# A two-layer decoder trunk on one core: 512-column moving operands for the second mixer's queries and keys, another bank for the compressor's scores, and half rows at the stage boundaries

**Profile.** One profiled execution on the slowest core, in us unless ns is written; L12 is line 12 of the kernel. 1 busy time (PEld: TensorE's weight loads), 2 busy tenths in 40 slices (PEclk: granted clock), 3 DMA queues, 4 the chain that ended last, 5 costly groups with the idle time before them and its releaser, 6 DMA issues.

```text
span 670.4 us, 10260 instructions
## 1 busy us (share of the span) xinstructions
PE 655.1 (98%) x3730; PEld 549.3 (82%) x3732; DVE 459.7 (69%) x621; ACT 381.7 (57%) x547; POOL 156.9 (23%) x123
## 2 busy tenths in 40 slices
PE   8999999899999999999999999999999999999996
PEld 5888877668688888888887999777788888888885
DVE  5597766786678787876457645576786878786632
ACT  6646444674666767675335533575476767676320
POOL 0321310000024443432001000481113444444000
PEclk9999989999999999999999999999999999999999
DMA  8976633005164535455653663302445363634701
GB/s 324 394 261 249 238 126 126 0 3 189 63 251 139 237 143 232 152 225 194 255 198 107 251 236 141 126 1 92 160 165 227 140 234 141 245 133 186 251 0 63
DMA packets 18651, 115.61 MB, mean 172 GB/s; under 512 B 2591, under 2 KB 3133, under 8 KB 5693
## 3 DMA queue, kind: packets, MB, share of 16 engines
q1 hardware_dynamic: 17469, 111.52, 45.0%
q10 hardware_dynamic: 1152, 3.67, 1.5%
HBM read 114.14 MB, written 1.05 MB: 172 GB/s over the span
## 4 chain that ended last, share of the span: by engine, by line
PE 89%; DVE 3%; ACT 2%; issue 2%; DMA 1%; POOL 1%; SPq 0%; DVEq 0%; POOLq 0%; ACTq 0%
PE ps L1719 22%; PE ps L1276 13%; PE ps L1278 13%; PE ps L1277 13%; PE ps L1721 11%; PE ps L1318 4%; DMA raw<-in_weights 1%; PE ps L1770 1%; PE ps L1498 1%; PE ps L1618 1%; PE ps L1759 1%; PE ps L1271 1%; PE ps L1476 1%; POOL rstd L1185 1%; PE ps L1544 1%
## 5 line engine op out<-in xcount | busy, mean ns | idle before, releaser
L704 DVE TENSOR_TENSOR wlo<-raw,whi 128x2048 fp32r<-128x2048 f32 x99 | 225.7, 2311 | 65.4 <-ACT whi L364 65.4
L364 ACT CAST whi<-raw 128x2048 fp32r<-128x2048 f32 x99 | 186.1, 1918 | 72.1 <-PE ps L1278 65.0
L1719 PE MATMUL ps<-xpair,whi 128*128 128x512 f32 x640 | 222.1, 393 | 0.0
L1721 PE MATMUL ps<-xpair,wlo 128*128 128x256 f32 x640 | 178.2, 279 | 0.0
L1719 PEld LDWEIGHTS ps<-xpair,whi 128*128 128x128 f32 x640 | 119.8, 187 | 27.0
L1721 PEld LDWEIGHTS ps<-xpair,wlo 128*128 128x128 f32 x640 | 120.6, 188 | 0.0
L1231 POOL TENSOR_TENSOR hidf<-act_g,conv 128x512 f32<-128x512 f32 x22 | 74.0, 3364 | 83.8 <-ACT act_g L608 83.8
L1276 PE MATMUL ps<-whi,xpair 128*128 128x512 f32 x168 | 68.3, 406 | 1.0 <-DVE pcm L936 0.8
L1278 PE MATMUL ps<-whi,hid_lo 128*128 128x512 f32 x176 | 68.5, 389 | 0.0
L1277 PE MATMUL ps<-wlo,hid_hi 128*128 128x512 f32 x176 | 68.5, 389 | 0.0
L1276 PE MATMUL ps<-whi,hid_hi 128*128 128x512 f32 x176 | 68.5, 389 | 0.0
(11 more groups left out here) (193 smaller groups left out, 973.4 us busy)
## 6 DMA issues: line engine op xcount, KB each, us to landing
raw<-in_weights SPq DMA_DIRECT2D x101, 1024.0 KB, 5.0
c_gpost<-in_gpost ACTq DMA_DIRECT2D x4, 512.0 KB, 4.9
raw<-in_weights SPq DMA_DIRECT2D x3, 512.0 KB, 8.3
c_gpre<-in_gpre ACTq DMA_DIRECT2D x3, 512.0 KB, 4.1
h<-in_x SPq DMA_DIRECT2D x2, 512.0 KB, 5.4
out<-h SPq DMA_DIRECT2D x4, 256.0 KB, 2.0
raw<-in_weights SPq DMA_DIRECT2D x2, 256.0 KB, 5.7
t<-in_masks SPq DMA_DIRECT2D x1, 512.0 KB, 12.6
```

What stands on the lines that cost most here:

```text
L364: act.copy(whi[:, slot, :], raw[:, slot, :]).then_inc(hi_done, 1)
L704: dve.tensor_tensor(wlo[:, slot, :], raw[:, slot, :], whi[:, slot, :].bitcast(F32), ALU.subtract).then_inc(lo_done, 1)
L1719: pe.matmul(ps[:, b0 + m, :], whi[:, slot, cols], xpair[:, kt].rearrange("p a c -> p (a c)"), start=kt == 0, stop=kt == KT - 1, skip_group ...
L1721: ins = pe.matmul(ps[:, b0 + m, 0:SEQ], wlo[:, slot, cols], xhi[:, kt, :], start=False, stop=kt == KT - 1, skip_group_check=True)
```

**Starting point.**

- Median of 3 runs: 671.26 us (669.39 to 671.41)
- The profiled execution: 672.15 us
- Its span (first to last instruction): 670.4 us
- Granted TensorE clock, mean: 0.994 of full speed
- Busy: PE, PEld, DVE, ACT, POOL: 98%, 82%, 69%, 57%, 23%
- HBM read: 114.14 MB, 172 GB/s over the span
- Chain that ended last: PE 89%, DVE 3%, ACT 2%, issue 2%, DMA 1%, POOL 1%
- Most costly on the chain: L1719 (FFN up, high) 22%, L1276 to L1278 13% each, L1721 11%

**Task.**

```python
h = x
for layer in range(DEPTH):                       # DEPTH = 2
    y = rmsnorm(h, norm_g[layer, 0])
    y = even_mixer(y, ...) if layer % 2 == 0 else odd_mixer(y, ...)
    h = h + rmsnorm(y, norm_g[layer, 1])
    y = conv_ffn(rmsnorm(h, norm_g[layer, 2]), ffn_w_up[layer], ...)
    h = h + rmsnorm(y, norm_g[layer, 3])
```

**Patch.** Three parts. In the second mixer, `channel_blocks` uses one matmul of 512 moving columns (high weights by high and low activations) and one of 256 (low weights by high activations); each block has a whole bank, the low half of it is copied by ACT to `xn` and added by DVE; chunks alternate between banks 0 to 3 and 4 to 7, and the values of chunk 5 go to banks 6 and 7. The compressor's scores go to bank 5, and the waits ahead of chunk 6 move. At the boundaries the first half row of tile 0 is multiplied by its gain ahead of the mean, the first two transposes go to another bank with a copy and a signal of their own, the first square writes PSUM, the order of out0's last blocks changes, and in out1 a slot is handed back one block later without a wait.

```diff
--- before.py
+++ after.py
@@ -288,6 +289,11 @@
 UP_BANK = (2, 6)
+LEAD = 2
+
+def lead_rows(p):
+
+    return ps[:, T_BANK[p] + 3, 0:LEAD * P].rearrange("p (k c) -> p k c", c=P)
@@ -403,7 +409,8 @@
             act.wait_ge(post_h, 2 * ((p - 1) * TT + t) + c + 1)
-            act.activation(xn[:, t, colhalf(c)], h[:, t, colhalf(c)], ACT.Square, scale=D ** -0.5,
+            spare = xn[:, t, colhalf(c)] if t or c else ps[:, T_BANK[p], :]
+            act.activation(spare, h[:, t, colhalf(c)], ACT.Square, scale=D ** -0.5,
                            accum_out=meanh[:, 0, t, c:c + 1]).then_inc(pre_sq, 1)
@@ -422,9 +429,14 @@
         for c in range(2):
+            k0 = 0
+            if t == 0 and c == 0:
+                k0 = LEAD
+                act.wait_ge(lead_tr, p)
+                act.copy(xhi[:, 0:LEAD, 0:P], lead_rows(p)).then_inc(lead_hi, 1)
             act.wait_ge(pre_tr, 2 * (p * TT + t) + c + 1)
-            act.copy(xhi[:, 4 * c:4 * c + 4, t * P:(t + 1) * P],
-                     ps[:, T_BANK[p] + 2 * t + c, :].rearrange("p (k c) -> p k c", c=P)).then_inc(pre_hi, 1)
+            act.copy(xhi[:, 4 * c + k0:4 * c + 4, t * P:(t + 1) * P],
+                     ps[:, T_BANK[p] + 2 * t + c, k0 * P:].rearrange("p (k c) -> p k c", c=P)).then_inc(pre_hi, 1)
@@ -677,10 +689,16 @@
                         sb_log(1, hd)
+                act.wait_ge(unit_used, ODD_END["unit", c])
                 if c in (0, 5):
-                    act.wait_ge(unit_used, ODD_END["unit", c])
+                    bank = 6 if c == 5 else 0
                     act.copy(vbuf[:, :, (c // 5) * BLK:(c // 5 + 1) * BLK],
-                             ps[:, 2 * (c % 2):2 * (c % 2) + 2, :]).then_inc(in_free_act, 1)
+                             ps[:, bank:bank + 2, :]).then_inc(in_free_act, 1)
+                else:
+                    for pair in range(2):
+                        b0 = 4 * (c % 2) + 2 * pair
+                        act.mul(xn[:, c % 2, pair * BLK:(pair + 1) * BLK].rearrange("p (m c) -> p m c", c=SEQ),
+                                ps[:, b0:b0 + 2, SEQ:2 * SEQ], SCALE if c % 2 else 1.0).then_inc(qk_copy, 1)
@@ -725,21 +743,37 @@
+    def pre_gain(p):
+
+        dve.wait_ge(gpre_in, 16 * p)
+        dve.wait_ge(post_h, 2 * (p - 1) * TT + 1)
+        dve.tensor_tensor(xn[:, 0, 0:BLK], h[:, 0, 0:BLK], c_gpre[:, 0:BLK], ALU.mult).then_inc(pre_hg, 1)
+
     def pre_normed(p, t):
-        dve.wait_ge(gpre_in, 16 * p)
         dve.wait_ge(pre_rstd, p * TT + t + 1)
         for c in range(2):
-            dve.scalar_tensor_tensor(xn[:, t, colhalf(c)], h[:, t, colhalf(c)], rstd[:, 0, t:t + 1],
-                                     c_gpre[:, colhalf(c)], ALU.mult, ALU.mult).then_inc(pre_xn, 1)
+            if t == 0 and c == 0:
+                dve.wait_ge(pre_hg, p)
+                ins = dve.tensor_scalar(xn[:, 0, 0:BLK], xn[:, 0, 0:BLK], rstd[:, 0, 0:1], None, ALU.mult)
+            else:
+                ins = dve.scalar_tensor_tensor(xn[:, t, colhalf(c)], h[:, t, colhalf(c)], rstd[:, 0, t:t + 1],
+                                               c_gpre[:, colhalf(c)], ALU.mult, ALU.mult)
+            ins.then_inc(pre_xn, 1)
...
         for c in range(2):
+            k0 = 0
+            if t == 0 and c == 0:
+                k0 = LEAD
+                dve.wait_ge(lead_hi, p)
+                dve.tensor_tensor(xlo[:, 0:LEAD, tok], lead_rows(p), xhi[:, 0:LEAD, tok].bitcast(F32),
+                                  ALU.subtract)
             dve.wait_ge(pre_hi, normed_until(p, t) + c + 1)
-            dve.tensor_tensor(xlo[:, 4 * c:4 * c + 4, tok],
-                              ps[:, T_BANK[p] + 2 * t + c, :].rearrange("p (k c) -> p k c", c=P),
-                              xhi[:, 4 * c:4 * c + 4, tok].bitcast(F32), ALU.subtract).then_inc(pre_lo, 1)
+            dve.tensor_tensor(xlo[:, 4 * c + k0:4 * c + 4, tok],
+                              ps[:, T_BANK[p] + 2 * t + c, k0 * P:].rearrange("p (k c) -> p k c", c=P),
+                              xhi[:, 4 * c + k0:4 * c + 4, tok].bitcast(F32), ALU.subtract).then_inc(pre_lo, 1)
@@ -770,6 +804,7 @@
         if p < 3:
+            pre_gain(p + 1)
             pre_ms_of(p + 1, 0)
@@ -935,7 +970,7 @@
                     pcm[:, CM * t:CM * (t + 1), 0:NC],
-                    ps[:, 6, P * t:P * (t + 1)].rearrange("p (k n) -> p k n", n=NCP)[:, :, 0:NC],
+                    ps[:, 5, P * t:P * (t + 1)].rearrange("p (k n) -> p k n", n=NCP)[:, :, 0:NC],
                     c_cmask[:, 0, t, :].unsqueeze(1).to_broadcast([P, CM, NC]), ALU.add)
@@ -1140,11 +1175,14 @@
                 c = step[1]
-                dve.wait_ge(unit_used, ODD_END["unit", c])
-
-                b0 = 4 * (c % 2)
-                dve.tensor_scalar(qkT[:, ODD_TILE[c]:ODD_TILE[c] + 4, :], psh[:, b0:b0 + 4, :],
-                                  SCALE if c % 2 else 1.0, None, ALU.mult).then_inc(turned_out, 1)
+                for pair in range(2):
+                    b0, tile = 4 * (c % 2) + 2 * pair, ODD_TILE[c] + 2 * pair
+                    dve.wait_ge(qk_copy, 2 * (c - 1) + pair + 1)
+                    ins = dve.scalar_tensor_tensor(
+                        qkT[:, tile:tile + 2, :], ps[:, b0:b0 + 2, 0:SEQ], SCALE if c % 2 else 1.0,
+                        xn[:, c % 2, pair * BLK:(pair + 1) * BLK].rearrange("p (m c) -> p m c", c=SEQ),
+                        ALU.mult, ALU.add)
+                ins.then_inc(turned_out, 1)
@@ -1268,7 +1306,12 @@
             for k in range(4 * c, 4 * c + 4):
-                ins = pe.transpose(psq[:, 4 * T_BANK[p] + 8 * t + k, :], xn[:, t, k * P:(k + 1) * P], c_identf[:])
+                at = 4 * T_BANK[p] + 8 * t + k
+                if t == 0 and k < LEAD:
+                    at += 12
+                ins = pe.transpose(psq[:, at, :], xn[:, t, k * P:(k + 1) * P], c_identf[:])
+                if t == 0 and k == LEAD - 1:
+                    ins.then_inc(lead_tr, 1)
             ins.then_inc(pre_tr, 1)
@@ -1302,8 +1345,10 @@
                 cols = slice(b * BLK + m * P, b * BLK + (m + 1) * P)
-                ins = three(psh[:, 4 * par + m, :], whi[:, slot, cols], wlo[:, slot, cols],
-                            xhi[:, kt, :], xlo[:, kt, :], kt == 0 and m % 2 == 0, kt == KT - 1, True)
+                pe.matmul(ps[:, 4 * par + m, :], whi[:, slot, cols], xpair[:, kt].rearrange("p a c -> p (a c)"),
+                          start=kt == 0, stop=kt == KT - 1, skip_group_check=True)
+                ins = pe.matmul(ps[:, 4 * par + m, 0:SEQ], wlo[:, slot, cols], xhi[:, kt, :], start=False,
+                                stop=kt == KT - 1, skip_group_check=True)
         ins.then_inc(unit_used, 1)
@@ -1321,6 +1366,10 @@
         def high(u, blocks, t):
+            if t == 0 and u == u0:
+                pe.wait_ge(lead_hi, p)
+                products(xhi, whi, u, blocks[0:LEAD], t)
+                blocks = blocks[LEAD:]
             pe.wait_ge(pre_hi, normed_until(p, t) + u - u0 + 1)
@@ -1423,7 +1472,9 @@
                     ins.then_inc(y_done[t], 1)
-            if b == 3 and tiles[-1] == TT - 1:
+                if blk == kts and b == 0 and t == 0:
+                    ins.then_inc(unit_used, 1)
+            if b == 3 and tiles[-1] == TT - 1 and blk + 1 != kts:
                 if kt == kts - 1:
@@ -1562,8 +1613,6 @@
                     pe.wait_ge(mask_cast, 1)
-                    pe.wait_ge(turned_out, 4)
-                    pe.wait_ge(cs_step, 1)
                     in_unit(u, 6, half)
@@ -1643,11 +1692,11 @@
             pe.wait_ge(vc_out, 1)
-            pe.wait_ge(turned_out, 1)
+            pe.wait_ge(turned_out, 4)
             for t in range(TT):
...
                     o = (NSA_PER * t + i) * 2 * NCP
-                    ins = pe.matmul(ps[:, 6, o:o + 2 * NCP], qkT[:, TQ + i, t * P:(t + 1) * P],
+                    ins = pe.matmul(ps[:, 5, o:o + 2 * NCP], qkT[:, TQ + i, t * P:(t + 1) * P],
                                     kcT[:].rearrange("p g n -> p (g n)"), start=True, stop=True)
@@ -1659,6 +1708,7 @@
     pe.wait_ge(lo_done, u)
+    pe.wait_ge(cs_step, 1)
     last_block(0)
@@ -1699,8 +1749,12 @@
     nsa_values(NI - 1)
-    out_blocks("out0", 0, EVEN_KT, xhi, xlo, 3, 5, operand)
-    out_proj("out0", 0, EVEN_KT, xhi, xlo, 5, operand)
+    out_blocks("out0", 0, EVEN_KT, xhi, xlo, 3, 4, operand)
+    out_blocks("out0", 0, EVEN_KT, xhi, xlo, 4, 5, operand, (0,))
+    out_blocks("out0", 0, EVEN_KT, xhi, xlo, 6, 7, operand, (0,))
+    out_blocks("out0", 0, EVEN_KT, xhi, xlo, 5, 6, operand, (0,))
+    out_blocks("out0", 0, EVEN_KT, xhi, xlo, 7, 12, operand, (0,))
+    out_blocks("out0", 0, EVEN_KT, xhi, xlo, 4, 12, operand, (1,))
@@ -1793,7 +1847,7 @@
-                pe.wait_ge(turned_out, EVEN_ROT + (2 if half == 0 else 4))
+                pe.wait_ge(turned_out, EVEN_ROT + 3 + half)
                 sb_scores(half)
@@ -1804,7 +1858,7 @@
             elif c == 5:
-                in_unit(u, 2, half)
+                in_unit(u, 6, half)
```

(6 more changed lines are left out.)

**Effect.** New time over old: 0.9924, so faster.

The kernel after takes 666.7 us in the median of six runs (666.06 to 668.81), the kernel before 671.34 in six runs on the same chip: a ratio of 0.9924, interval 0.9907 to 0.9941. The forecast was 666.8. The profiled execution of after took 666.70 us, with a span of 664.7.

What follows compares the result with a forecast made beforehand. TensorE was taken as the bound, busy 655.1 of 670.4 us. Terms 1.7 + 0.8 + 1.6 + 0.2 + 0.8 + 0.3 - 0.2 = 5.2 gave 666.95 against the profiled 672.15, stated as 666.8, range 664.9 to 669.3.

Steps and rivals of the forecast that it cites:

- Compressor wait: Behind the compressor's scores: unit 6 no longer waits for DVE's read, 0.8 us gained.
- The clock behind it: Unit 6 behind the scores: PE's clock stays full instead of 1.2 GHz, 1.6 us gained, bounds 0 and 1.6.
- Rival 1: Behind the scores: low clock stays, from narrow matmuls or by falling in another low stretch; 668.4 us, chance 0.20.
- First boundary: First stage boundary: earlier tile 0 output and gain ahead bring 0.8 us, bounds 0.3 and 1.1.
- Second and third boundary: Later stage boundaries: tile 1's chain gives the gain back, extra subtraction makes each 0.1 us worse.
- Attention: Second mixer's attention: scores of pair 2 no longer wait for ACT's value copy, 0.2 us gained; next 1.38 us wait stays.
- The cover: First head pair in the attention: POOL's split slack before PE's sums shrinks from 4.25 to about 2.2 us.
- Hand-back in out1: Second output projection: PE no longer stops for its own result before handing back a weight slot, 0.3 us gained.
- The ACT hold: Second mixer's chunks: rival that ACT, held to chunk end, splits weights late and PE starves; 679 us, chance 0.04.
- Queries and keys: Second mixer's channel units: 128 pairs replace triples, 0.3592 to 0.3459 us each, 1.7 us gained, bounds 0 and 2.0.
- the second low clock: Attention behind the 1.38 us wait: 3.5 us at 0.51 clock expected to stay, no gain counted.

Runs made afterwards that it cites:

- e_chan: Kernel before with only the queries' and keys' part (512- and 256-column pairs, ACT copies, DVE adds, values in banks 6 and 7): 671.48 us, ratio 0.9987.
- e_wait: Kernel after, with unit 6 waiting again for DVE's read of the compressor's scores: 668.98 us in 7 runs, ratio 0.994.
- e_order: Kernel after, with the first output projection's last blocks in the old order: 669.87 us in a single run.
- e_nogain: Kernel after without the half row multiplied by its gain ahead, ACT's first square writing to its old place: 666.86 us in a single run.
- e_nolead: Kernel after without the first copies ahead at the boundaries (four transposes, one copy, one subtraction): 666.66 us in a single run.
- e_ms: Kernel after, with tile 1's second mean on DVE between the halves of tile 0's low-part subtraction: 667.65 us.
- e_own8: Kernel after, with PE stopping ahead of each of the eight channel units until its own previous unit is done: 671.21 us.
- e_loop: Kernel after, with PE's eight channel units issued from a hardware loop of two turns in place of a straight list: 666.66 us.
- e_entry: Kernel after, with three transposes of the identity into an unused bank ahead of the first channel unit: 669.23 us.
- e_idle: Kernel after, with PE waiting ahead of the first channel unit until ACT has copied the first values out: 668.16 us.
- e_ms5: Kernel after, with tile 1's mean between the halves of tile 0's low-part subtraction, timed again: 667.39 us in 6 runs, ratio 0.9899.

**Why the prediction was right.**

The total came out, 666.7 for 666.8, and so did most steps, each judged by its own stretch.

- **Compressor wait: right.** 0.8 forecast, 0.93 measured. **The clock behind it** came out too, 1.54 for 1.6, but e_chan and e_wait show that the idle stretch is not enough to make the clock fall. The full 1.6 was the price in the profiled execution; the kernel before pays for a fall in some executions only (18 of 41 with a mean clock of 0.996 or less). Rival 1 tied it to the narrow matmuls, which after still has, with the clock at 1.00. The Trainium skill (TensorE: Matmul & The Clock Gate, section What's actually happening) says that the point at which the clock rises at a kernel's start varies from run to run. These traces show a chance of another kind: behind the same 0.77 us the clock fell once and stayed twice.
- **First boundary: right in kind, a little small.** 0.8 forecast, 1.02 measured. The scale took 487 ns, as worked out, and the square into PSUM 603 ns against 634 for the other squares. The order of blocks gave the 0.68 of the sum (e_order); the gain ahead, with the square's new place, gave 0.34 (e_nogain) where the sum had 0.22 for it. Tile 0's transposes came 0.78 earlier against PE's last output matmul (1.31 to 0.53), not 0.90.
- **Second and third boundary: right.** Tile 0 is ready earlier, tile 1's chain gives it back (e_nolead, e_ms); -0.06 for -0.2.
- **Attention: right.** 0.18 for 0.2, and the next wait stayed 1.38 us. The cover held, by less than I said: POOL's split of the first pair took 2.95 us in place of 1.01, beside a DVE split of 2.62 that ended at 424.08, and ended at 424.95, 0.5 us ahead of PE's first sum rather than 2.2.
- **Hand-back in out1: right**, 0.42 for 0.3. **The ACT hold: right**, no idle PE ahead of any channel unit; two copies took 1.09 us.
- **Queries and keys: the mis-sized term.** 1.7 forecast, 0.86 measured. The step was "Same columns, same banks as the up stage; so I take the whole." The 128 pairs ran at 0.3532, not 0.3459, in this profile and at 0.353 to 0.354 in every other one but that of e_own8. The price of 0.3459 had come from an up stage at the quick pace (0.3469 when its steps are counted from the first pair to the last), and the other up stage of that profile was quick too: of the 28 up stages in the 14 profiles of this case 8 took 112.79 us. One row of a stage said nothing of its spread.
- **Not in the sum at all:** the second low clock did not occur in after's execution (1.52 gained, where I expected none), and the start took 0.74 longer, up to the first score matmul, with no new wait of PE's there. Before's start is the shortest of the 14 profiles, which lie between 93.15 and 94.36. Together with the pairs they nearly cancel (1.52 - 0.74 - 0.84). The hit at 0.1 us is partly luck; the steps that don't hang on the clock add up to 0.93 + 1.02 - 0.06 + 0.86 + 0.18 + 0.42 = 3.35 us, and the other 1.3 of the 4.64 between the medians I put down to the clock and the paces in these runs. The mean clocks support the first part, but how much each gave is not shown.

What sets a stream's pace stays open. Excluded, by one execution each, are the straight list (e_loop), the products just ahead of it (e_entry), a single stop ahead of the first unit (e_idle) and the units' own weights and banks (five units that are slow in after are quick in e_own8). What ACT, DVE and the transfers do beside it was not varied by itself; their busy times are nearly the same in e_ms5's quick and slow up stage (75.1 and 75.0 us of ACT, 90.0 and 89.8 of DVE). That the runs of e_ms5 lie in two groups because of it is argued from their distance, 2 us, not shown.

**What to carry to other kernels.**

Take the price of a matmul form from several stretches and executions before multiplying it by 128, and ask of a low-clock stretch in how many executions it occurs, from the mean clock of every run, before counting it in full. At a boundary ask which tile's chain ends last: what makes the other tile earlier is given back, and one short instruction (a mean of 0.2 us) moved ahead of a long one on the same queue gave 0.29 to 0.37 us at each. A wait that is removed by reordering one engine's queue can return one step later, as over half of one did in the attention (1.54 saved, 0.88 given back).

**What the runs showed of the hardware.**

A 512- and a 256-column matmul in turn have two steady paces at the full clock, 346.9 and 353.6 ns per pair, 2.1 us over an up stage. In the quick one the starts step by 230 and 117 ns each time in most stages; in the slow one by 233 and 117, 241 and 120, 236 and 113, over and over, for a whole stage. The Trainium skill (TensorE: Matmul & The Clock Gate, section Back-to-back issue gap) gives single matmuls a gap by which such a pair would take an estimated 325 ns; both measured paces lie above it.
